# The first key group's norms and halves four ticks earlier, and most of the output stage's inputs prepared inside the last key group

### Which function is being tuned?

```python
mod = c_act @ w_ada[l] + b_ada[l]
h = rms_norm(x, g_norm_mix[l]) * (1.0 + scale_a) + shift_a
proj = h @ w_in[l]
qa, ka, va, qb, kb, vb, f_logit = jnp.split(proj, split_idx, axis=-1)
...
ya = swa_sink_attention(qa, ka, va, sinks[l], slopes)      # window of 2 chunks
yb = forgetting_attention(qb, kb, vb, log_f)               # all keys s <= t
y = jnp.concatenate([rms_norm(ya, g_grp_a[l]), rms_norm(yb, g_grp_b[l])], axis=-1)
x = x + gate_a * (y @ w_out[l])
h = rms_norm(x, g_norm_ffn[l]) * (1.0 + scale_f) + shift_f
g, u = jnp.split(h @ w_gate_up[l], 2, axis=-1)
x = x + gate_f * ((jax.nn.silu(g) * u) @ w_down[l])
return rms_norm(x, g_final)
```

### What does the change do?

In the first stage the loads of halves 2 and 3 and of the token rows for their norms are issued earlier, two of the four token squares run ahead of the plan, and the remaining ones, the row of 1/rms and the scaling, rounding and low parts move about four ticks forward. In the last key group three of the four y groups are normalised (1/rms by Ln and Exp with a Newton step), transposed through the projections' PSUM banks and split, and rows 0 and 1 of w_out are split by ScalarE and GpSimd; w_out's second panel is loaded there. The output stage then begins with the products of rows 0 and 1, prepares only the fourth y group, and gives the low parts of the first gate and the first up panel to GpSimd.

```diff
+    def __init__(self, k, stack, base):
+        self.k, self.base = k, base
         self.raw0 = k.sbuf("o_raw0", [P, DT * FW], F32, stack)
-        self.raw_in = k.sem("o_raw_in0")
+        self.raw1 = self.at("o_raw1", [P, DT * FW], F32, 20)
+        self.t_hi, self.t_lo = self.at("in_t_hi", [P, DT, OWN], F32R, 64), self.at("in_t_lo", [P, DT, OWN], F32R, 72)
+        self.y_sq = self.at("y_squares", [P, 3, WA], F32, 64)
+        self.wo_hi = [self.at("wo_hi0", [P, D], F32R, 173), self.at("wo_hi1", [P, D], F32R, 116)]
+        self.wo_lo = [self.at("wo_lo0", [P, D], F32R, 177), self.at("wo_lo1", [P, D], F32R, 120)]
+        self.raw_in, self.raw1_in = k.sem("o_raw_in0"), k.sem("o_raw_in1")
+
+    def at(self, name, shape, dt, kb):
+        return self.k.nc.alloc_sbuf_tensor_at(name, shape, dt, offset=self.base + kb * 1024)
...
-        for lag, part in enumerate(("hs", "hh", "hw")):
-            for n, first in ((2, 7), (3, 9)):
-                for i, rows in enumerate((range(0, 3), range(3, 6), range(6, 8))):
-                    extra[first + i + lag].append((part, n, rows))
-        loads[11].append(("x", 4))
-        loads[13].append(("x", 5))
+        blocks = (range(0, 3), range(3, 6), range(6, 8))
+        for part, first, second in (("hs", (3, 3, 4), (4, 5, 6)), ("hh", (4, 4, 5), (8, 8, 9)), ("hw", (5, 5, 6), (9, 9, 10))):
+            for n, ticks in ((2, first), (3, second)):
+                for rows, t in zip(blocks, ticks):
+                    extra[t].append((part, n, rows))
+        loads[8].append(("x", 4))
+        loads[12].append(("x", 5))
...
-        for g, first in {1: 1, 2: 5, 3: 10, 4: base[0] + 2}.items():
+        self.AHEAD_SQ = 2
+        for g, first in {1: -2, 2: 5, 3: 10, 4: base[0] + 2}.items():
             for i in range(4):
                 b = self.stats[g][0] + i
-                extra[first + i].append(("sq", b))
-                if b + MISC < self.stats[-1][0] + 4:
-                    loads[first + i + 1].append(("st", b + MISC))
+                if b >= self.AHEAD_SQ:
+                    extra[first + i].append(("sq", b))
+                    if b + MISC < self.stats[-1][0] + 4:
+                        loads[first + i + 1].append(("st", b + MISC))
             extra[first + 3].append(("rs", g))
             extra[first + 4].append(("nw", g))
-        self.rt_at = {7: 1, 12: 2, base[0] + 5: 3, base[0] + 9: 4}
+        self.rt_at = {3: 1, 12: 2, base[0] + 5: 3, base[0] + 9: 4}
...
+        self.EARLY_Y = [2, 3, 0]
+        self.yt_at = {base[3] + 14 + i: i for i in range(3)}
+        for i in range(3):
+            extra[base[3] + 1].append(("yq", i))
+            extra[base[3] + 13 + i].append(("ys", i))
+        extra[base[3] + 2].append(("yr",))
+        extra[base[3] + 3].append(("yw",))
+        for r in range(2):
+            extra[base[3] + 15 + r].append(("wo", r))
...
+            load_x(2)
+            load_st(3)
             load_raw(5)
-            load_x(2)
+            load_st(4)
             load_x(3)
...
+            sp.wait_ge(E["late_acc"], DT * len(plan.LATE))
+            sp.dma_start(ahead.raw1[:, 0:KG * D].rearrange("p (t c) -> p t c", c=D),
+                         d["w_out"].rearrange("o (t p) n -> p (o t) n", p=P)[:, KG:2 * KG, :]).then_inc(ahead.raw1_in, 16)
...
+                elif item[0] == "wo":
+                    r = item[1]
+                    pool.wait_ge(E["wo_hi"], r + 1)
+                    nc.gpsimd.tensor_tensor(ahead.wo_lo[r][:, :], ahead.raw0[:, r * D:(r + 1) * D], f32(ahead.wo_hi[r][:, :]), ALU.subtract)
...
+                elif item[0] == "yt":
+                    i = item[1]
+                    slot, rows = y_rows(i)
+                    bank = bank_of(A["yt", i])
+                    pe.wait_ge(E["y_scaled"], i + 1)
+                    for q, t in enumerate(rows):
+                        last = nc.tensor.transpose(bank[:, q * P:(q + 1) * P], y[:, slot, t * P:(t + 1) * P], k.ident[:, :])
+                    last.then_inc(E["job_done"], 1)
...
+            for b in range(plan.AHEAD_SQ):
+                square(b)
...
+                elif item[0] == "yq":
+                    i = item[1]
+                    act.wait_ge(E["job_free"], A["c", 7] + 1)
+                    act.wait_ge(E["y_done"], NPAIR)
+                    act.wait_ge(E["job_done"], A["k", NG - 2, NPAIR - 1, 1] + 1)
+                    nc.scalar.activation(ahead.y_sq[:, i, :], group_y(i), ACT.Square,
+                                         accum_out=y_ss[:, i:i + 1]).then_inc(E["y_sq"], 1)
...
+                elif item[0] == "yt":
+                    i = item[1]
+                    slot, rows = y_rows(i)
+                    n = A["yt", i]
+                    act.wait_ge(E["job_done"], n + 1)
+                    for q, t in enumerate(rows):
+                        last = nc.scalar.activation(ahead.t_hi[:, t, slot * P:(slot + 1) * P], acc[n % NACC][:, q * P:(q + 1) * P],
+                                                    ACT.Copy, scale=k.cols[:, V_GGRP + t:V_GGRP + t + 1])
+                    last.then_inc(E["yt_hi"], 1)
+                elif item[0] == "wo":
+                    r = item[1]
+                    act.wait_ge(ahead.raw_in, 16)
+                    if r == 0:
+                        act.wait_ge(E["w_lo"], len(plan.wunits))
+                    else:
+                        u = max(u for u, unit in enumerate(units) if unit[0:2] == ("b", NG - 2))
+                        act.wait_ge(E["p_done"], plan.first_piece[u + 1])
+                    nc.scalar.activation(ahead.wo_hi[r][:, :], ahead.raw0[:, r * D:(r + 1) * D], ACT.Copy).then_inc(E["wo_hi"], 1)
...
+            nc.scalar.preload_act_table_set("sqrt_and_others")
...
+                elif item[0] == "ys":
+                    i = item[1]
+                    dve.wait_ge(E["y_inv"], 1)
+                    nc.vector.tensor_scalar(group_y(i), group_y(i), y_rstd[:, i:i + 1], None, ALU.mult).then_inc(E["y_scaled"], 1)
...
+                elif item[0] == "yt":
+                    i = item[1]
+                    slot, rows = y_rows(i)
+                    n = A["yt", i]
+                    dve.wait_ge(E["yt_hi"], i + 1)
+                    for q, t in enumerate(rows):
+                        cols = slice(slot * P, (slot + 1) * P)
+                        last = nc.vector.scalar_tensor_tensor(ahead.t_lo[:, t, cols], acc[n % NACC][:, q * P:(q + 1) * P],
+                                                              k.cols[:, V_GGRP + t:V_GGRP + t + 1], f32(ahead.t_hi[:, t, cols]),
+                                                              ALU.mult, ALU.subtract)
...
+        BY_POOL = (NM, NM + 1)
...
+        def to_split(n):
+
+            if n >= NM:
+                return part(raw[n % NRAW], n), *parts(n)
+            t0, nt, hi, lo = wo_more[n]
+            whole = part(raw[n % NRAW], n)
...
+                def mixed_rows(i, rows, halves=range(2)):
+                    for half in halves:
+                        cols = slice(half * HW, (half + 1) * HW)
+                        for t in rows:
+                            if t >= READY:
+                                low_done(pe, t // KG)
+                            if i == 0 and t >= DT // 2:
+                                pe.wait_ge(S_["t_lo"], 1)
+                            hi, lo = wo_row(t)
+                            last = split_product(nc, bank[2 * i + half][:, :], t_hi[:, t, i * P:(i + 1) * P],
+                                                 t_lo[:, t, i * P:(i + 1) * P], hi[:, cols], lo[:, cols], t == 0, t == DT - 1)
+                        if rows.stop == DT:
+                            last.then_inc(S_["mix"], 1)
+
+                for i in (1, 0):
+                    mixed_rows(i, range(0, READY))
+                pe.wait_ge(S_["y_scaled"], 1)
+                group_transposes(0, y)
+                for i in (1, 0):
+                    mixed_rows(i, range(READY, KG))
+                mixed_rows(0, range(KG, 2 * KG))
+                mixed_rows(0, range(2 * KG, DT))
+                mixed_rows(1, range(KG, 2 * KG))
+                mixed_rows(1, range(2 * KG, DT), [0])
+                x_transposes(0)
+                mixed_rows(1, range(2 * KG, DT), [1])
...
-                nc.scalar.preload_act_table_set("sqrt_and_others")
-                for n in range(NT):
-                    nc.scalar.activation(bank[n][:, 0:WA], group_y(n), ACT.Square, accum_out=ssq[:, n:n + 1]).then_inc(S_["y_sq"], 1)
-                act.wait_ge(S_["y_sq"], NT)
-                act.wait_ge(S_["y_sq_dve"], NT)
-                nc.scalar.activation(root[:, :], ssq[:, :], ACT.Sqrt, bias=k.eps[:, 0:1], scale=1.0 / WA).then_inc(S_["y_root"], 1)
...
+                split(1)
+                act.wait_ge(S_["y_sq_dve"], 1)
+                nc.scalar.activation(root[:, 0:1], ssq[:, 0:1], ACT.Sqrt, bias=k.eps[:, 0:1], scale=1.0 / WA).then_inc(S_["y_root"], 1)
+                split(2)
+                high_y(0)
```

(70 more changed lines are left out.)

91 lines of the change are left out of this document (49 added, 42 removed).

### Where does the old version spend its time?

The page is one execution under the profiler, slowest core; times in us unless marked ns, Lnnn a source line. Parts: engine busy times, 40 slices in busy tenths (PEclk is TensorE's granted clock), DMA queues, the critical chain, the costliest instruction groups (busy, mean ns, idle before and its releaser), DMA issues. The chain is left out here.

```text
span 695.8 us, 10083 instructions; the slowest of 8 cores (678.5 to 695.8 us)
## 1 busy us (share of the span) xinstructions
PE 594.5 (85%) x3717; PEld 537.9 (77%) x3717; DVE 412.9 (59%) x829; ACT 321.4 (46%) x593; POOL 223.8 (32%) x169
## 2 busy tenths in 40 slices
PE   2458866897998999999989979567899999999995
PEld 1358856787897897988978868455899999997884
DVE  0883579743783479675865554785555555357324
ACT  4037565683772556646543231463244444364321
POOL 3006145147983866757382732000000000000000
PEclk9659887998998999999999989769899999999999
DMA  8988944719497376615355670099135553467301
GB/s 246 329 252 268 313 147 130 234 49 317 146 285 221 85 267 211 231 44 200 99 174 182 186 254 1 2 323 310 61 99 183 181 195 120 139 236 246 146 1 60
DMA packets 46694, 124.79 MB, mean 179 GB/s; under 512 B 3710, under 2 KB 23606, under 8 KB 45494
## 3 DMA queue, kind: packets, MB, share of 16 engines
q1 hardware_dynamic: 46646, 124.15, 55.7%
HBM read 123.02 MB, written 1.11 MB: 178 GB/s over the span
## 5 line engine op out<-in xcount | busy, mean ns | idle before, releaser
L611 POOL TENSOR_TENSOR w_lo<-w_raw,w_hi 128x512 fp32r<-128x512 f32 (+1 forms) x84 | 118.1, 1433 | 183.8 <-ACT w_hi L877 183.8
L1614 DVE TENSOR_TENSOR o_lo<-o_raw,o_hi 128x3072 fp32r<-128x3072 f32 (+2 forms) x24 | 74.1, 3089 | 42.7 <-ACT o_hi L1524 42.7
L85 PE MATMUL p_acc<-h_halves,w_hi 128*128 128x256 f32 (+1 forms) x232 | 83.5, 360 | 10.3 <-DVE v_b L1239 7.2
L85 PE MATMUL p_acc<-w_hi,h_halves 128*128 128x264 f32 (+2 forms) x272 | 82.6, 304 | 9.0 <-DVE q_b L1236 5.2
L85 PE MATMUL o_bank<-o_hi,in_t_hi 128*128 128x384 f32 (+1 forms) x256 | 84.9, 331 | 3.0 <-DVE in_t_lo L1663 3.0
L86 PE MATMUL o_bank<-o_lo,in_t_hi 128*128 128x384 f32 (+1 forms) x256 | 83.1, 325 | 0.0
L87 PE MATMUL o_bank<-o_hi,in_t_lo 128*128 128x384 f32 (+1 forms) x256 | 83.1, 324 | 0.0
L86 PE MATMUL p_acc<-w_lo,h_halves 128*128 128x264 f32 (+2 forms) x272 | 79.4, 292 | 0.0
L86 PE MATMUL p_acc<-h_halves,w_hi 128*128 128x256 f32 (+1 forms) x232 | 79.1, 341 | 0.0
L87 PE MATMUL p_acc<-w_hi,h_halves 128*128 128x264 f32 (+2 forms) x272 | 79.1, 291 | 0.0
L87 PE MATMUL p_acc<-h_halves,w_lo 128*128 128x256 f32 (+1 forms) x232 | 78.9, 340 | 0.0
(11 more groups left out here) (185 smaller groups left out, 1300.2 us busy)
## 6 DMA issues: line engine op xcount, KB each, us to landing
o_raw<-in_w_gate_up SPq DMA_DIRECT2D x12, 1536.0 KB, 8.2
w_raw<-in_w_pan SPq DMA_DIRECT2D x34, 512.0 KB, 5.8
tokens<-in_w_ada SPq DMA_DIRECT2D x32, 512.0 KB, 7.1
bias<-nf_rows SPq DMA_DIRECT2D x24, 512.0 KB, 7.9
o_raw<-in_w_down SPq DMA_DIRECT2D x7, 1536.0 KB, 6.8
x_half<-in_x_half SPq DMA_DIRECT2D x9, 1024.0 KB, 7.4
ada<-in_w_ada SPq DMA_DIRECT2D x16, 512.0 KB, 14.6
tokens<-in_x_tok SPq DMA_DIRECT2D x16, 512.0 KB, 10.7
```

The lines of the kernel that those rows point to most:

```text
L85: nc.tensor.matmul(out, a_hi, b_hi, start=first, stop=False)
L611: last = nc.gpsimd.tensor_tensor(w_lo[:, slot, rows, 0:w], raw_part(n)[:, rows, :], f32(w_hi[:, slot, rows, 0:w]), ALU.subtract)
L1614: nc.vector.tensor_sub(lo, whole, hi).then_inc(w_lo, 1)
```

### How long did it take before?

| | us |
|---|---|
| three runs | 694.64, 705.95, 708.97 (median 705.95) |
| the profiled execution | 697.65 |
| its span, slowest core / fastest core | 695.8 / 678.5 |
| PE busy (share of the span) | 594.5 (85%) |
| PEld busy | 537.9 (77%) |
| DVE busy | 412.9 (59%) |
| ACT busy | 321.4 (46%) |
| POOL busy | 223.8 (32%) |

### What was expected?

TensorE was taken as the limit except in two places where it is not full. The terms -4 - 8 - 4.5 + 2 = -14.5 us, off the profiled 697.65, gave about 683 us, 8 in 10 between 671 and 698.

### Faster or slower?

New time over old: 0.9915, so faster.

The kernel got faster by 0.85%: the ratio of its time to that of the kernel before is 0.9915, 95% interval 0.9892 to 0.9938. Its four runs took 687.79 to 689.98 us (median 688.91), those of the kernel before 694.55 to 708.97 (median 700.3, four runs). Two of those four, 705.95 and 708.97 us, fell in a slow state in which any kernel takes some per cent longer, so the ratio, here and in every experiment, compares fast runs alone. 683 us was forecast.

The account below looks back on a forecast made before the run.

Parts of the forecast that it names:

- The first key group: From 100 to 120 us TensorE lost 7.4 us; moving the halves' VectorE work forward gives 4 us back.
- The start of the output stage: First product came 11.9 us after the output stage began; with rows and y groups ready it starts at once, 8 us gained.
- the pause for x: Products pause 4.6 us at 487.03 for normalised x; two gate/up splits on GpSimd remove it, 4 to 5 us gained.
- its 8.6 us: Estimated GpSimd time for one 128x3072 low part in the output stage, where VectorE's group took 3.1 us on average.
- The work added to the last key group: Twelve transposes, their splits and the squares in the last key group cost about 2 us on TensorE's path.

### Why was the prediction wrong in its size?

The main cause of the outcome: starting the output stage with work already prepared moved the first gate product 12.3 us nearer to the end of the first stage, and preparing it lengthened the last key group by 5.7 us, while moving the first key group's norms gained nothing that the time shows. What is left is 5.5 us by the marks of the two profiles and 0.85% (about 6 us) by the timed runs. Run by themselves, the part at the output stage gave a ratio of 0.9917 and the part at the first key group 0.9986 with an interval that includes 1. The forecast had a gain of 14.5 us. Of the 9 us that are missing, 4.7 are of the first key group (4 forecast, 0.7 lost by the marks), 3.7 of the work added to the last one (2 forecast, 5.7 measured), 0.2 of the output stage's head and the pause together, and 0.4 came behind them.

- **The first key group, forecast at 4 us: nothing clear of the noise.** The step said that VectorE was overloaded from 100 to 120 us and idle from 60 to 80, and that evening it out would give TensorE half of its lost time. VectorE's busy time was indeed evened out (6.1 to 14.0 us in the early stretch). But TensorE's gaps ahead of key group 0 shrank only from 14.7 to 13.4 us (16 cores with the old order, 48 with the new), because the transposes of 1/rms were put at tick 3 and TensorE now stood for 5.3 us at them, early in the run (core 0). And its busy time for the same work grew by 2.7 us: the granted clock over the whole stretch was 0.80 instead of 0.85, and over 60 to 80 us 0.81 in the kernel after instead of 0.91 (means). From 58 to 64 us TensorE of the slowest core was busy 0.20 us, and from 64 to 70 us its clock was 0.58, mostly the lower level of 1.2 GHz. The forecast treated a gap as time alone and did not count what follows it at the lower level. So key group 0 begins 1.3 us later, counted from the first projection. From there to key group 3 five of the six profiles with the new order are 2.6 us shorter than the two with the old one; the sixth, that of the kernel after, is not, and from 120 to 220 us its clock was 0.80 on six cores. With this part alone key group 3 began 2.4 us earlier than before, and behind it all but 0.5 us was lost again. What shortens the middle and what takes it back is not shown.
- **The start of the output stage, forecast at 8 us, and the pause for x, forecast at 4.5: 12.3 us together, but not in these parts.** The first product came a full 11.8 us nearer to the last product of stage one, since the chain of the last y group runs under the products of the prepared rows. The way from there to the first gate product gave 0.4 us. The two terms were wrong by about 4 us each, in opposite directions; that their sum came out is luck. The 4.6 us of pause that the forecast started from were also those of the slowest core: over the 8 cores the pause was 2.8 us before and 1.6 after, and a new wait of up to 1.6 us for the low part of x came behind it.
- **Why the pause stayed.** The step said that with two of the low parts on GpSimd the residual would no longer stand behind them on VectorE, and so TensorE would not wait. The residual did come at once. But VectorE's scaling of x, one instruction of 128x1024, took 5.63 us on the slowest core instead of 0.75: it began 1.7 us after GpSimd's subtraction of 128x3072 (6.8 us and more) and ended 0.6 us after it. That subtraction was late because its panel was: the first gate panel landed 11.8 to 16.0 us after the first product with w_out, before the change 4.1 to 7.9, as the shortened head had moved the products forward by more than the load. Cut into eight pieces, GpSimd's work let the scaling finish in 1.4 us on the core where it had taken 3.7, and the first gate product came 1.7 us earlier; then TensorE's gaps from the first gate product to the end grew by 2.1 us, with waits for GpSimd's low parts, and the kernel's ratio stayed at 0.9914. With the subtraction whole but the two w_out rows split in the output stage, in two kernels, the panel landed 11.3 to 14.0 us after the first product, the scaling took 0.75 us on half of the 16 cores and 2.2 at most, and the pause was gone on all of them. So it is not the choice of GpSimd alone that holds VectorE, but that its subtraction still ran when the scaling was due. The forecast had priced its 8.6 us as a length only (measured: 6.8 to 7.2), not what it does to VectorE.
- **The work added to the last key group, forecast at 2 us: 5.7.** 0.9 us of it are the transposes ahead of the last projection, 3.4 lie behind it, where 13.2 us became 16.7; 1.4 came earlier in the group. These 1.4 us are not explained: from the group's first job to the start of the late sums (the last part of c_act @ w_ada) it is 62.7 us before, 64.1 after and 64.1 again with GpSimd's subtractions in pieces, but 62.5 with the output stage's part alone and 63.2 with the first key group's part alone. The forecast took transposes, splits and squares together at 2 us of TensorE's path and left out the other engines' queues. But behind the last projection the last attention units pass from TensorE to ScalarE to VectorE and back, every queue in order, and the added copies stand in those queues. That the added work there is the cause is shown by taking it away: with the y groups six ticks earlier and the two rows split in the output stage the stretch was 13.2 us again. With the rows alone in place it was 18.3, with the y groups alone 15.8. The stretch on core 6 before, after, and with both taken away (ScalarE's busy time is the fourth figure behind the length, VectorE's the third):

```profile
433.23:446.10 12.87, 7.65 (x54) 5.88 (x53) 10.28 (x33) 5.83 (x15) 0.00 (x0) 0.99 0.00 0
435.94:453.22 17.28, 12.41 (x58) 9.73 (x57) 12.49 (x41) 9.14 (x21) 5.80 (x4) 0.65 0.00 0
432.76:445.92 13.16, 7.93 (x55) 6.13 (x53) 10.29 (x33) 7.12 (x16) 0.00 (x0) 0.97 0.00 0
```

Only part of the 3.4 us is added waiting. Over the 8 cores TensorE's idle time there grew by 0.9 us (5.1 to 5.9) and its busy time by 2.6 (8.1 to 10.7): four transposes of 0.6 us in all, and the same products at a clock of 0.82 instead of 0.95. The clock fell with the added work and came back when it was taken away; how the 3.4 us divide between waits and clock was not isolated.
- **What fell among the explanations.** That moving the y groups away would shorten the group by itself: it made the stretch 1.7 us longer, as VectorE's scalings of y (0.42 us for two) then met GpSimd's low parts and the mask behind one of them, and took 3.15 and 2.50 us.

The Trainium skill, page "SBUF — State Buffer", section "SBUF: two separate sides", says that VectorE and GpSimd share a pair of ports as an exclusive lock, held for a whole instruction, when VectorE's instruction is in a two-port mode, or reads two SBUF inputs while GpSimd reads SBUF. The traces agree for the scalings: on all 8 cores of the changed kernel that of x ends 0.5 to 0.6 us after GpSimd's first subtraction, and it takes 1.31 to 5.63 us by how long that still runs, 0.75 us where GpSimd is idle.

### What carries over to other kernels?

Work moved from a full stretch into "idle" engines ahead of a barrier has to be priced by the tail it joins: there the critical path is a chain through several in-order queues, and copies of about 1 us, few and small against the idle share, made it 3.4 us longer. Before a large instruction is given to GpSimd, look at what VectorE runs beside it: one scaling of 0.4 or 0.75 us on the critical path can wait for the whole of it. Look also at when its input lands: moving the consumer forward can leave the load behind. And a gap that moves to an earlier place is not harmless even if it gets smaller; compare the granted clock behind it, not only the busy share.

### What did the hardware show that was not expected?

- VectorE's TENSOR_SCALAR on SBUF operands waits for GpSimd's running TENSOR_TENSOR: 0.75 us alone, 1.3 to 5.63 us beside an instruction of 6.8 us on all 8 cores; two of 128x64 took 0.42 us alone, and 3.15 beside one of 2.4 and one of 1.3 us. VectorE's TENSOR_TENSOR with an operand in PSUM took its usual 0.69 us while GpSimd's second subtraction ran (from 480.4 us on, 7.2 us long, core 6):

```profile
485.71 0.69 DVE L1780 TENSOR_TENSOR o_bank<-o_bank,gate_row 128x512 f32<-128x512 f32 x1
486.43 0.69 DVE L1782 TENSOR_TENSOR x<-o_bank,x 128x512 f32<-128x512 f32 x1
```

- Splitting an instruction of GpSimd costs: 128x3072 in one took 6.8 us, eight of 128x384 about 1.0 each, 8 us and more together.
- In one profile of the kernel after, 6 of the 8 cores kept a mean granted clock of 0.80 from 120 to 220 us, between the two levels, with TensorE busy 96.6 of 100 us; the two others had 0.93 and 0.95. The other profiles of kernels with the same first part did not show it there. In that profile the way from key group 0 to key group 3 was 238.3 us, in the five others 235.3 to 235.7, so the marks after the change are some 2.7 us late from there on. The time of that run, 689.98 us, is 1.1 us above the median of 688.91. The clock record holds a steady 0.81 in long stretches, the same share as in the kernels with the rows of w_out split in the output stage from 506 us on. Core 0 of that run:

```profile
120.00:220.00 100.00, 96.61 (x625) 88.00 (x625) 56.83 (x154) 61.82 (x139) 61.60 (x46) 0.80 0.67 211
```
